# Expert tiles in another order: one tile beside the mixer, with 106 of its V rows

### What does this kernel compute?

```python
x1 = layer_norm(ALPHA * x + mix, p['ln1_g'], p['ln1_b'])
...
gate = jax.nn.softmax(sc, axis=-1)                    # idx, gate: 8 heads x 16 experts
h = jnp.einsum('nhkd,nd->nhk', peer_u[ii], xi)
a = jax.nn.gelu(h.astype(f32), approximate=False) * gi
out = jnp.einsum('nhk,nhkd->nd', a.astype(x.dtype), peer_v[ii])
x2 = layer_norm(ALPHA * x1 + peer(x1, p), p['ln2_g'], p['ln2_b'])
```

### What was edited?

The order of the tiles goes from 1, 0, 2, 3, 4 to 1, 2, 3, 0, 4. Only tile 1 stands beside the mixer, which is spread over 120 of its 128 slots instead of 184 of 192. A new function `v_rows` fixes which V rows follow each half step of two U rows: 106 within tile 1, the others spread over the later half steps, never nearer than 8 slots behind their U rows, and 8 at the end. The choice of experts for tile 0 moves into tile 3. The rings of row buffers are cut anew (U: 10, 8 and 12 places; V: 6, 4 and 15; before 7, 6 and 10, and 9, 6 and 19), gates follow two groups of four slots behind for every tile, and indices, gates and activations have three buffers instead of two.

```diff
-ORDER = [1, 0, 2, 3, 4]
+ORDER = [1, 2, 3, 0, 4]
+MIXED = ORDER[:1]
-EARLY = 72
+EARLY = 48
-U_PLACES = ([0, 1, 2, 3, 4, 5, 10], [0, 1, 2, 3, 10, 11], [0, 1, 2, 3] + list(range(6, 12)))
-V_PLACES = ([0, 1, 2, 3, 4, 5, 6, 7, 8], [0, 1, 2, 3, 4, 5], [0, 1, 2, 3, 4, 5] + list(range(9, 22)))
-V_LAG = {1: 4, 0: 4, 2: 8, 3: 8, 4: 8}
-GATE_LAG = 4
+U_PLACES = (list(range(10)), list(range(6)) + [9, 10], list(range(6)) + list(range(9, 15)))
+V_PLACES = (list(range(6)), list(range(4)), list(range(4)) + list(range(6, 17)))
+BEHIND, V_IN_MIXED = 8, 106
+GATE_GROUPS = 2
-SPREAD = 184
-CHOSEN_FROM, CHOSEN_TO = 50, 112
+SPREAD = 120
-SLOT, LANDING, IN_FLIGHT = 2.6, 4.0, 4
+ROW, LANDING, IN_FLIGHT = 1.3, 4.0, 4
+def v_rows():
+    order = [(t, k) for t in ORDER for k in range(n_slots(t))]
+    steps = [(t, c) for t in ORDER for c in range(n_slots(t) // HALF_STEP)]
+    mixed = sum(n_slots(t) for t in MIXED) // HALF_STEP
+    rows, ends, done = {}, {}, 0
+    for s, step in enumerate(steps):
+        if s < mixed:
+            upto = V_IN_MIXED * (s + 1) // mixed
+        else:
+            upto = V_IN_MIXED + (len(order) - BEHIND - V_IN_MIXED) * (s + 1 - mixed) // (len(steps) - mixed)
+        upto = max(done, min(upto, HALF_STEP * (s + 1) - BEHIND))
+        rows[step] = order[done:upto]
+        for t, k in rows[step]:
+            if k + 1 == n_slots(t):
+                ends[steps[s + 2]] = t
+        done = upto
+    return rows, order[done:], ends
...
 def schedule():
-    tops = [[("top", 0, h)] for h in range(4)] + [[("choose", 0, 0), ("sc", 0, 1)], [("index", 0, 0)]]
-    tops += [[("top", 0, h)] for h in range(4, 8)] + [[("choose", 0, 1)], [("index", 0, 1), ("fold",)]]
-    rate = sum(cost(e) for e in mix + tops) / SPREAD
+    rate = sum(cost(e) for e in mix) / SPREAD
-    for t in ORDER[:2]:
+    for t in MIXED:
...
 def rows_on_vector(items):
-        came = max(came + HALF_STEP * SLOT, done[n - IN_FLIGHT] + LANDING if n >= IN_FLIGHT else 0.0)
+        came = max(came + (HALF_STEP + len(ROWS[step])) * ROW, done[n - IN_FLIGHT] + LANDING if n >= IN_FLIGHT else 0.0)
...
 GpSimd
-            for t in ORDER:
-                first, end = slot_base[t], slot_base[t] + n_slots(t)
-                for q in range(first, end):
-                    u_row(q)
-                    if q - V_LAG[t] >= first:
-                        v_row(q - V_LAG[t])
-                for q in range(end - V_LAG[t], end):
-                    v_row(q)
+            for t, c in ROWS:
+                rows = [slot_base[o] + k for o, k in ROWS[t, c]]
+                for i in range(HALF_STEP):
+                    u_row(slot_base[t] + HALF_STEP * c + i)
+                    for q in rows[1:] if i else rows[0:1]:
+                        v_row(q)
+            for o, k in TAIL:
+                v_row(slot_base[o] + k)
...
 ScalarE
-                S.activation(stat[0:tn, 48:49], ident[0:tn, 0:1], ACT.Sqrt)
+                if norms[0] > 1:
+                    act.wait_ge(warm_s, norms[0] - 1)
+                S.activation(stat[0:tn, 48:49], ident[0:tn, 0:1], ACT.Sqrt).then_inc(warm_s, 1)
```

More of the change, by code:

```diff
@@ L59 @@
 AHEAD = 2
-AHEAD_PLACES = 7
+AHEAD_PLACES = 4
 _SMALL = [("bu", 4), ("ident", 128), ("fold", 64), ("are", GP), ("aim", GP), ("ldt", GP), ("bb", 2 * GP * GC),
@@ L79, in choices @@
     return CHOICES.get(t, [(0, 4), (4, 8)])
+def v_rows():
[15 more added lines that the diff above has]
+    return rows, order[done:], ends
+ROWS, TAIL, ENDS = v_rows()
 def part_of(t, h):
@@ L105, in schedule @@
     first = [[("top", 1, 2)], [("top", 1, 3)], [("choose", 1, 1), ("sc", 1, 2)], [("index", 1, 1)]]
-    first += [[("top", 1, h)] for h in range(4, 8)] + [[("choose", 1, 2)], [("index", 1, 2), ("sc", 0, 0)]]
+    first += [[("top", 1, h)] for h in range(4, 8)] + [[("choose", 1, 2)], [("index", 1, 2)]]
     parts = [(j, kv) for j in range(1, 4) for kv in range(2)]
@@ L125, in schedule @@
     mix += [[("sc", 2, 0), ("sc", 2, 1)], [("wait",)]] + [[("top", 2, h)] for h in range(2)] + [[("choose", 2, 0)], [("index", 2, 0)]]
-    tops = [[("top", 0, h)] for h in range(4)] + [[("choose", 0, 0), ("sc", 0, 1)], [("index", 0, 0)]]
-    tops += [[("top", 0, h)] for h in range(4, 8)] + [[("choose", 0, 1)], [("index", 0, 1), ("fold",)]]
     cost = lambda entry: sum(sum(COST[i[0]]) for i in entry)
-    rate = sum(cost(e) for e in mix + tops) / SPREAD
+    rate = sum(cost(e) for e in mix) / SPREAD
     slots, placed = 0, 0.0
-    for t in ORDER[:2]:
+    for t in MIXED:
         for c in range(n_slots(t) // HALF_STEP):
             s.append(("peer", t, c))
-            if c == 1 and t != ORDER[0]:
-                s.append(("final", ORDER[0]))
+            if (t, c) in ENDS:
+                s.append(("final", ENDS[t, c]))
             for k in range(HALF_STEP):
@@ L147, in schedule @@
         s.append(("last", t))
-    assert not mix and not tops
+    assert not mix
     late = [[("top", 2, 2)], [("top", 2, 3), ("sc", 2, 2)], [("choose", 2, 1)], [("index", 2, 1)]]
     late += [[("top", 2, h)] for h in range(4, 8)] + [[("choose", 2, 2)], [("index", 2, 2)]]
[L152 to L155, removed]
+    for t in ORDER[1:]:
+        if t > 1:
+            s.append(("banks", t))
+        nxt, every = [], 3 if t else 2
+        if t != ORDER[-1]:
+            o = ORDER[ORDER.index(t) + 1]
+            nxt = [("sc", o, 0), ("sc", o, 1)] + [("top", o, h) for h in range(4)] + [("choose", o, 0), ("index", o, 0)]
+            nxt += [("top", o, h) for h in range(4, 8)] + [("choose", o, 1), ("index", o, 1)] + ([] if o else [("fold",)])
         for c in range(n_slots(t) // HALF_STEP):
             s.append(("peer", t, c))
-            if c == (3 if t == 2 else 4):
-                s.append(("final", ORDER[ORDER.index(t) - 1]))
+            if (t, c) in ENDS:
+                s.append(("final", ENDS[t, c]))
             if late and c >= 2 and (c < 6 or c % 2 == 0):
                 s += late.pop(0)
-            elif not late and t < 4 and c >= 8 and c % 3 == 2 and nxt:
+            elif not late and c >= (8 if t else 2) and c % every == every - 1 and nxt:
                 s.append(nxt.pop(0))
-        assert t == 4 or not nxt
+        assert not nxt
         s.append(("last", t))
-    s.append(("final", ORDER[-1]))
+    s += [("tail",), ("final", ORDER[-1])]
     return s
@@ L185, in half_steps_behind @@
 def half_steps_behind(items, lag):
-    out, held, begun, between = [], [], False, False
+    out, held, begun = [], [], False
     for item in items:
@@ L195, in half_steps_behind @@
                 h[0] -= 1
[L196 to L203, removed]
             while held and held[0][0] <= 0:
@@ L211, in rows_on_vector @@
 def rows_on_vector(items):
-    steps = [(t, c) for t in ORDER[:2] for c in range(n_slots(t) // HALF_STEP)]
+    steps = [(t, c) for t in MIXED for c in range(n_slots(t) // HALF_STEP)]
     load = []
@@ L217, in rows_on_vector @@
         for item in order:
-            if item[0] == "peer" and item[1] not in ORDER[:2]:
+            if item[0] == "peer" and item[1] not in MIXED:
                 break
@@ L225, in rows_on_vector @@
     out, vector, tensor, came, done = set(), 0.0, 0.0, 0.0, []
-    for n, (t, c) in enumerate(steps):
-        came = max(came + HALF_STEP * SLOT, done[n - IN_FLIGHT] + LANDING if n >= IN_FLIGHT else 0.0)
+    for n, step in enumerate(steps):
+        came = max(came + (HALF_STEP + len(ROWS[step])) * ROW, done[n - IN_FLIGHT] + LANDING if n >= IN_FLIGHT else 0.0)
         vector = max(vector, came) + HALF_STEP * DOT
         tensor = max(tensor + load[1][n], came)
-        ready = c * HALF_STEP - STEP_SLOTS
-        last = c + 1 == n_slots(t) // HALF_STEP
-        for k in range(max(0, ready), ready + HALF_STEP + (STEP_SLOTS if last else 0)):
+        for t, k in ROWS[step]:
             if k and vector + V_BY_VECTOR < tensor + V_BY_TENSOR:
@@ L446, in hybrid_step @@
         early_rows = [view(15104 + 1024 * i, DM) for i in range(5)]
-        ring_u = [view(5888 + 1024 * i, DM) for i in range(4)] + early_rows[0:2] + [wring[:, i, :] for i in (0, 1, 2, 3, 6, 7)]
-        ring_v = [view(a, DM) for a in (9984, 20224, 21248, 22272)] + [disc[:, 0:DM], small[:, SM["h0"][0]:SM["h0"][0] + DM]] + \
-                 early_rows[2:5] + [wring[:, 4 + i, :] for i in range(2)] + [view(27008 + 1024 * i, DM) for i in range(4)] + \
+        ring_u = [view(a, DM) for a in (5888, 6912, 7936, 8960, 21248, 22272)] + early_rows[0:3] + [wring[:, i, :] for i in (6, 7, 0, 1, 2, 3)]
+        ring_v = [view(a, DM) for a in (9984, 20224)] + [disc[:, 0:DM], small[:, SM["h0"][0]:SM["h0"][0] + DM]] + \
+                 early_rows[3:5] + [wring[:, 4 + i, :] for i in range(2)] + [view(27008 + 1024 * i, DM) for i in range(4)] + \
                  [xT[:, :, :].rearrange("p a b -> p (a b)")[:, DM * i:DM * i + DM] for i in range(4)] + \
-                 [hgT[:, :, :].rearrange("p a b -> p (a b)")[:, DM * i:DM * i + DM] for i in range(2)] + [view(11008, DM)]
+                 [view(11008, DM)]
```

(109 more changed lines are left out.)

38 lines of the change are left out of this document (17 added, 21 removed).

### Where does the old version spend its time?

The page is one execution under the profiler, slowest core; times in us unless marked ns, Lnnn a source line. Parts: engine busy times, 40 slices in busy tenths (PEclk is TensorE's granted clock), DMA queues, the critical chain, the costliest instruction groups (busy, mean ns, idle before and its releaser), DMA issues.

```text
span 1934.9 us, 16786 instructions
## 1 busy us (share of the span) xinstructions
PE 1548.0 (80%) x4829; PEld 765.5 (40%) x4829; DVE 1308.0 (68%) x3093; ACT 436.4 (23%) x1034; POOL 1230.8 (64%) x1370
## 2 busy tenths in 40 slices
PE   7998969888997887796479687877878786777776
PEld 5797655445554443352134232322323232222222
DVE  7831358898887877758898777566777536444445
ACT  1343112254423220301121111111212112111111
POOL 0083026776677565667777777777777767777772
PEclk9989979989999898898799999989989998999999
DMA  6363459998999998989999999999999999999996
GB/s 228 121 156 97 131 208 332 394 333 325 347 378 396 348 371 324 389 298 352 399 408 404 409 410 409 409 410 410 409 409 410 409 409 409 410 409 409 409 410 257
DMA packets 186700, 675.08 MB, mean 349 GB/s; under 512 B 20977, under 2 KB 23457, under 8 KB 186193
## 3 DMA queue, kind: packets, MB, share of 16 engines
q0 software_dynamic: 167056, 609.25, 81.5%
q1 hardware_dynamic: 17632, 59.51, 8.6%
q10 hardware_dynamic: 1920, 5.24, 0.7%
HBM read 669.71 MB, written 3.69 MB: 348 GB/s over the span
## 4 chain that ended last, share of the span: by engine, by line
DMA 25%; PE 23%; POOL 21%; DVE 19%; issue 9%; ACT 2%; ACTq 0%; POOLq 0%; SPq 0%; DVEq 0%
DMA region<-in_pu,region 10%; PE bank L1022 7%; DMA wring<-in_pu,region 6%; DMA region<-in_pv,region 6%; POOL region L690 5%; POOL region L677 5%; POOL wring L677 5%; DVE region L1484 3%; PE bank L917 3%; DMA small<-in_pv,region 3%; DVE wring L1484 2%; PE first_banks L917 2%; POOL xT L690 1%; PE bank L731 1%; POOL discretisation L690 1%
## 5 line engine op out<-in xcount | busy, mean ns | idle before, releaser
L1022 PE MATMUL bank<-region,small 128*128 128x512 f32 (+1 forms) x724 | 364.2, 645 | 106.7 <-ACT small L1775 64.5
L690 POOL DMA_INDIRECT region<-in_pv,region x320 | 332.3, 1039 | 160.1 <-issue 78.3
L1484 DVE CUSTOM_DVE_ANT_0 wring<-wring,first_banks 128x1024 f32<-128x1024 f32 x228 | 275.7, 1220 | 204.0 <-DMA wring<-in_pu,region 202.9
L677 POOL DMA_INDIRECT region<-in_pu,region x298 | 306.1, 1027 | 160.0 <-issue 80.7
L677 POOL DMA_INDIRECT wring<-in_pu,region x278 | 272.4, 980 | 108.8 <-issue 70.1
L1484 DVE CUSTOM_DVE_ANT_0 region<-region,first_banks 128x1024 f32<-128x1024 f32 x156 | 189.3, 1220 | 128.5 <-DMA region<-in_pu,region 127.6
L1022 PEld LDWEIGHTS bank<-region,small 128*128 128x128 f32 (+1 forms) x724 | 136.8, 199 | 316.5 <-issue 223.8
L1022 PE MATMUL bank<-region 128*128 128x512 f32 x364 | 173.5, 612 | 38.3 <-DMA region<-in_pv,region 25.0
L1484 DVE CUSTOM_DVE_ANT_0 region<-region 128x1024 f32<-128x1024 f32 x142 | 171.5, 1225 | 38.3 <-DMA region<-in_pu,region 37.0
L1783 ACT ACTIVATE region<-region 128x4 f32<-128x4 f32 x144 | 29.6, 205 | 721.6 <-DVE region L1484 721.4
L1775 ACT ACTIVATE small<-small,region 128x128 f32<-128x128 f32 (+1 forms) x315 | 101.9, 385 | 238.0 <-DVE region L1453 213.4
(11 more groups left out here) (362 smaller groups left out, 2408.9 us busy)
## 6 DMA issues: line engine op xcount, KB each, us to landing
wring<-in_w SPq DMA_DIRECT2D x100, 512.0 KB, 7.0
region<-in_pv,region POOLq DMA_INDIRECT x320, 11.6
region<-in_pu,region POOLq DMA_INDIRECT x298, 9.8
wring<-in_pu,region POOLq DMA_INDIRECT x278, 14.4
region<-in_w SPq DMA_DIRECT2D x4, 512.0 KB, 6.4
small<-in_small ACTq DMA_DIRECT2D x1, 1669.0 KB, 8.3
xT<-in_xT SPq DMA_DIRECT2D x1, 1536.0 KB, 12.5
region<-in_x SPq DMA_DIRECT2D x3, 512.0 KB, 14.9
```

The lines of the kernel that those rows point to most:

```text
L677: pool.indirect_dma_start(ring_u[u_at.place[q]], None, io["pu"], bass.IndirectOffsetOnAxis(ind[:, k:k + 1], 0)).then_inc(g_u[u_at.place[q] ...
L690: pool.indirect_dma_start(ring_v[v_at.place[q]], None, io["pv"], bass.IndirectOffsetOnAxis(ind[:, k:k + 1], 0)).then_inc(g_v[v_at.place[q] ...
L1022: last = mm(bank[6 + hf][0:tn, :], diagonal[diag_at[d]][:, 0:tn], ring_v[v_at.place[q]][:, 512 * hf:512 * hf + 512], start=k == 0, stop=t ...
L1484: V.tensor_tensor_reduce(out=ring_u[u_at.place[q]], in0=ring_u[u_at.place[q]], in1=first_banks[:, :] if t > 1 else x1[t], scale=1.0, scala ...
```

### How long did it take before?

| | before |
|---|---|
| median time of 3 runs (lowest to highest) | 1941.1 us (1939.59 to 1943.85) |
| profiled execution: time, span | 1936.74 us, 1934.9 us |
| PE busy | 1548.0 us (80%) |
| VectorE busy | 1308.0 us (68%) |
| ScalarE busy | 436.4 us (23%) |
| GpSimd busy | 1230.8 us (64%) |
| DMA moved, mean | 675.08 MB, 349 GB/s |
| chain that ended last | DMA 25%, PE 23%, POOL 21%, DVE 19%, issue 9%, ACT 2% |

### What happened to the run time?

Slower: a run takes 1.5% more time than it did.

| | before | after |
|---|---|---|
| median time (8 runs each) | 1939.17 us | 1967.04 us |
| lowest to highest | 1934.64 to 1943.85 us | 1965.58 to 1969.19 us |
| ratio after / before, 95% interval | | 1.0147 [1.0134, 1.0161] |
| span of the profiled execution | 1934.9 us | 1968.1 us |

The change makes the kernel 28 us slower. The profiled executions lie 33.2 us apart.

The account below looks back on a forecast made before the run. TensorE and VectorE were to bound the mixed stretch, gathers alone the rest: 264 + 442 + 918 x 1.282 + 35 = 1918 us of span, some 5 us more as a time: 1923 us, range 1896 to 1956.

Parts of the forecast that it names:

- The balance: Mixed stretch against gathers alone: 150 gathers moved behind add about 192 us, so the stretch must fall under about 459 us.
- the forecast of 1212 us: From the end of the mixed stretch to the kernel's end: 918 gathers at 1.282 us each plus 35 us.
- the length of the stretch: First expert gather to last gather beside the mixer: from about 650 us to 442 us, between 422 and 462 us.
- some 760 us of work: TensorE and VectorE work left in the mixed stretch, of 1,045 us; 380 us each if the planner balances them.
- transfers would press less: Mixed stretch: reason for taking 442 us, between 90% and 82% busy engines; transfers had held single rows up by 18 us.
- What leaves the stretch: Engine work leaving the mixed stretch: 64 dot products (84 us), 86 V rows (about 142 us), choice for tile 0 (about 59 us).
- The rival named in the prediction: Mixed stretch: the mixer's chain, output projection to choice of tile 2, keeps it near 485 us; 1966 us; slower had 0.24.
- the 90% of 300 to 600 us: TensorE and VectorE both busy 90% there, 82% over the whole stretch; used for a stretch of 422 or 462 us.

### Why was the prediction wrong?

It forecast 1923 us (1896 to 1956) with 0.66 for faster; the kernel takes 1967 us, 28 us more than the 1939 us before. The stretch meant below runs from the first expert gather at 264 us to the last one issued while the mixer of tiles 2 to 4 still runs. Its three parts are attention, the gates up to the output projection (the gate part), and the norms up to the choice of tile 2 (the last part).

**What held.** The balance was set up rightly: the change takes 150 gathers out of the stretch in which the mixer runs and puts them behind it, where each costs 1.28 us. Measured, 914 gathers behind the stretch took 1173 us, 1.28 us each, and the forecast of 1212 us from the end of the stretch to the end of the kernel was met by 1211.6 us. So the stretch had to fall below about 459 us for a gain, as the prediction said.

**The step that failed** is the length of the stretch: forecast 442 us, measured 492 us, from 657 us before. It came from some 760 us of work of TensorE and VectorE together, split evenly, 380 us each, with both busy 86% of the time, on the argument that transfers would press less. Both terms were off. To 757 us the two are busy 429 and 359 us, 789 us in all, 29 us more than taken. What leaves the stretch was sized well (285 us; measured, 290 us), but it was taken from the work up to 900 us, 1045 us, while the stretch before ends at 921 us and the work up to 922 us is 1079 us. With 789 us and 86% the stretch would be 459 us, no gain either. The larger miss is the share: 789 us is 80% of twice 493 us, no more than the 82% of the stretch before. The lighter load of transfers brought no higher share: VectorE waited 49 us for U rows in the stretch after and 52 us before, with 64 rows more. Nor is the even split to be had part by part: in the gate part TensorE is busy 181.6 of 188 us and VectorE 130.2 us, with almost all V rows there on VectorE already (41, and 4 on TensorE).

**The main cause.** The mixer of tiles 2 to 4 has a length of its own, and the gathers fill the DMA queue beside it. Take gathers away and the mixer shortens by less than they cost elsewhere. With the whole change, 150 gathers fewer, the stretch is 165 us shorter and the rest 198 us longer: 33 us. The run that lets only 32 instead of 106 V rows stand beside the mixer shows it most plainly: 74 rows left, the stretch shortened by 39 us, the time rose by 66 us to 2032.79 us, and attention still took 181 us (192 us with 106 rows), with the queue at 215 GB/s. The two engines' share of the stretch was 73% there: with fewer gathers it falls. With 120 rows the time was 1963.69 us, no clear difference. The transfer time lost against 409 GB/s in the stretch rose from 96 to 124 us, 28 of the 33 us. The attention part has the most of it: 255 GB/s over 192 us after, 338 over 216 us before. VectorE waited there 35 us for TensorE's matmuls of the mixer and of the choice for tile 1, and 8 us for gathers. In the kernel before with its mixer packed into 120 slots, the order of the tiles untouched, the queue ran at 304 GB/s from 264 to 391.5 us, against 343 before and 284 after the change. What made the rest of that difference was not separated.

**What it was not.** Not the length of the V ring against the U ring: with two places moved from U to V the kernel took 1970.62 us. Not the stage of gathers alone, which runs at 407 GB/s against 409 before, about 5 us of the 33. Not where within the mixer the gathers stand: with more of them beside attention the kernel took 1974.76 us. Whether more row buffers in all would let GpSimd run far enough ahead to fill attention was not tried; with 6 + 6 instead of 7 + 9 in the kernel before, and the choice for tile 0 moved 12 slots earlier, it took 1962.76 us, 25 us more, so buffers may matter, which this run does not separate from the earlier choice. The later gates of tile 1 (two groups of four slots behind, one before) were not tried alone either.

**The rival named in the prediction** had the mixer's own chain hold the stretch near 485 us, at 1966 us. That is what happened, at 492 and 1967 us, though it looked for the chain in the output projection, the norms and the choice of tile 2: the norms and that choice lost 33 us of transfer time against 25 us before, attention, which it did not name, 72 us against 37 us. So its figure came out closer than its account. The profile before held the warning: the attention and the last part then had 128 and 97 gathers beside them and the queue still lost 37 and 25 us. The prediction read the 90% of 300 to 600 us as a share that the engines can hold with fewer gathers, but of the 540 us that the two were busy there, 280 us were the gathers' own dot products and V rows, which go with the gathers.

The Trainium skill (Perfetto Trace Analysis, Optimization Strategy) says that where a kernel has several regimes with different busiest engines, interleaving them can help. This trace agrees: the change interleaves less, and the queue's mean rate from the first gather to the end of the stretch falls from 349 GB/s (264 to 922 us before) to 305 GB/s (264 to 757 us after).

### What carries over to other kernels?

When transfers are hidden beside compute, price a transfer moved away from it by two numbers: what it costs where it lands (here 1.28 us) and what the stretch gives back per transfer removed (1.10 us for the first 150, with which the choice for tile 0 left too; 0.52 us for the next 74). An engine's busy share in a mixed stretch contains the filler's own work; before raising it in an estimate, subtract that work and ask how long the chain that is left takes alone. And where GpSimd stands at a full ring, its consumers are late, which says nothing yet about the ring: here two places moved from U to V shortened its stops at V places in attention from 75 to 52 us and the time not at all.

### What was not expected of the hardware?

Gathers of 4 KB rows by GpSimd hold 409 GB/s for whole stretches, from 1000 to 1900 us before and in nearly all slices from the seventeenth on after. The Trainium skill (DMA: Bandwidth & Descriptors, Where 436 GB/s comes from) puts the fabric's ceiling at 435 GB/s and says that for transfers between HBM and SBUF the HBM side, about 358 GB/s, binds. Here one core read from HBM at 409 GB/s, so the measurement decides and the lower figure is no bound for this kernel.

GpSimd can hardly make up a stop. Where it waits for nothing, as from 1199 to 1220 us in the kernel after, it issues a gather every 1.25 us (0.94 us busy, 0.30 us between), hardly faster than the 1.28 us that each gather takes in the stage of gathers alone. In the attention part after the change it stood 78 us for rows not used yet, and 72 us of transfer time were lost there (before, 30 and 37 us).

The granted TensorE clock, as the mean of a stretch, also fell where the gathers were thinned: 0.84 in the attention part after, where TensorE was busy 158.6 of 192 us; 0.91 from 264 to 480 us before, with 185.0 of 216 us; and 0.79 with 32 V rows, with 120.0 of 181 us. How much of the attention part's length that clock makes was not separated, but the length did not follow it: with more gathers laid beside attention the clock was 0.90 and the part took 192 us as well.
